# A fused encoder trunk on one core: each block's result rows are written by a transfer on ScalarE's queue instead of GpSimd's

### Which function is being tuned?

```python
def hier_moe(x, norm_g, w_rg, w_re, w_gate, w_up, w_down):   # t = 512 tokens, d = 1024
    h = rms_norm(x, norm_g).reshape(t, d)
    ...
    # top-1 of 4 groups, top-2 of its 8 experts: 1024 (token, expert) pairs over 32 experts
    ...
    def expert_block(args):
        xblk, e = args
        return (jax.nn.silu(xblk @ w_gate[e]) * (xblk @ w_up[e])) @ w_down[e]   # D_EXPERT = 512

    yb = lax.map(expert_block, (xb, block_e)).reshape(buf, d)
    y = jax.ops.segment_sum(yb.astype(jnp.float32) * buf_w[:, None], buf_tok, num_segments=t)
    return x + y.reshape(bsz, s, d).astype(x.dtype)
```

### What does the change do?

ScalarE now issues the write of `yrow` right behind its own copy, after waiting for that copy by `y_done`; GpSimd only adds up the number of blocks, so that it waits for the same count behind the loop. The first 128 rows of zeros, whose landing counts as the first free buffer on `y_out`, are written by ScalarE too, so that all counts of `y_out` come from one queue. Bytes and shapes of the transfers are the same.

```diff
--- before.py
+++ after.py
@@ -534,12 +534,10 @@
             pl.dma_start(out[0], x[0]).then_inc(x_kept, 16)
 
             zero = rot[:, :, :].rearrange("p a t -> p (a t)")
-            for i in range(MAXBLK * BLK // P):
-
-                pl.dma_start(ybuf[i * P:(i + 1) * P, :], zero).then_inc(y_out if i == 0 else zero_out, 16)
+            for i in range(1, MAXBLK * BLK // P):
+                pl.dma_start(ybuf[i * P:(i + 1) * P, :], zero).then_inc(zero_out, 16)
             cnt = pl.alloc_register("pl_blocks")
             pl.reg_mov(cnt, 0)
-            glob = pl.alloc_register("pl_row")
             with pl.Fori(0, DEPTH) as l:
                 def W(s, per, c):
                     pl.wait_ge(s, l * per + c)
@@ -579,17 +577,9 @@
                 pl.wait_ge(zero_out, 16 * (MAXBLK * BLK // P - 1))
                 W(routed, 1, 1)
                 pl.sem_inc(passed_pl, 1)
-                pl.reg_mov(glob, 0)
                 with pl.Fori(0, NE) as e:
                     nb = pl.value_load(nblk[0:1, bass.ds(e, 1)], min_val=1, max_val=8)
-                    with pl.Fori(0, nb):
-                        c = pl.snap(cnt)
-                        g = pl.snap(glob)
-                        pl.wait_ge(y_done, c + 1)
-                        pl.dma_start(ybuf[bass.ds(g * BLK, BLK), :].rearrange("r (h c) -> h r c", h=2), yrow)\
-                            .then_inc(y_out, 16)
-                        pl.reg_add(cnt, cnt, 1)
-                        pl.reg_add(glob, glob, 1)
+                    pl.reg_add(cnt, cnt, nb)
                 c = pl.snap(cnt)
                 pl.wait_ge(y_out, c * 16 + 16)
                 pl.sem_inc(passed_pl, 1)
@@ -901,11 +891,13 @@
                 .then_inc(const_in, 16)
             ac.dma_start(cst[:, 0:P], consts[:, 0:P]).then_inc(const_in, 16)
             ac.wait_ge(ms_in, 3)
+            ac.dma_start(ybuf[0:P, :], rot[:, :, :].rearrange("p a t -> p (a t)")).then_inc(y_out, 16)
             ac.sem_inc(row_done, 1)
             cnt = ac.alloc_register("ac_blocks")
             prep = ac.alloc_register("ac_prepared")
             ac.reg_mov(cnt, 0)
             ac.reg_mov(prep, 0)
+            glob = ac.alloc_register("ac_row")
             with ac.Fori(0, DEPTH) as l:
                 def W(s, per, c):
                     ac.wait_ge(s, l * per + c)
@@ -1078,6 +1070,7 @@
                     ac.reg_add(prep, prep, 1)
 
                 take_rows()
+                ac.reg_mov(glob, 0)
                 with ac.Fori(0, NE) as e:
                     nb = ac.value_load(nblk[0:1, bass.ds(e, 1)], min_val=1, max_val=8)
                     with ac.Fori(0, nb):
@@ -1088,7 +1081,12 @@
                         ac.wait_ge(y_full, c + 2)
                         ac.wait_ge(y_out, c * 16 + 16)
                         ac.activation(yrow, bank[4][:, :], ACT.Copy).then_inc(y_done, 1)
+                        g = ac.snap(glob)
+                        ac.wait_ge(y_done, c + 1)
+                        ac.dma_start(ybuf[bass.ds(g * BLK, BLK), :].rearrange("r (h c) -> h r c", h=2), yrow)\
+                            .then_inc(y_out, 16)
                         ac.reg_add(cnt, cnt, 1)
+                        ac.reg_add(glob, glob, 1)
 
 
         @block.vector
```

### What does the profiler show before the change?

How to read it: one execution, slowest core, us unless ns; L and a number is a source line. 1 busy time by engine, 2 the same in 40 slices (tenths; PEclk the granted TensorE clock), 3 DMA queues, 4 the chain that set the end, 5 groups by cost and what they waited for, 6 DMA issues and landing times.

```text
span 2433.5 us, 31574 instructions
## 1 busy us (share of the span) xinstructions
PE 2171.8 (89%) x10294; PEld 1269.3 (52%) x10295; DVE 899.2 (37%) x1744; ACT 697.3 (29%) x1189; POOL 232.0 (10%) x227
## 2 busy tenths in 40 slices
PE   5989999999799898989479899899997998989893
PEld 4767667788533333333156676677885333333331
DVE  4775464435411111111248654744454111111112
ACT  4336543232211111111134365432322111111110
POOL 2050031000000000000101400410000000000001
PEclk9989999999899999999779899999998999999997
DMA  9522011135399999999811221121353999999995
GB/s 292 219 70 70 35 70 70 70 112 178 137 381 391 390 390 393 390 390 393 289 44 70 70 70 38 67 72 67 139 180 130 390 391 393 390 392 392 390 391 196
DMA packets 264013, 547.66 MB, mean 225 GB/s; under 512 B 43936, under 2 KB 46176, under 8 KB 263760
## 3 DMA queue, kind: packets, MB, share of 16 engines
q1 hardware_dynamic: 221856, 497.06, 55.0%
q0 software_dynamic: 41824, 49.32, 6.4%
q10 hardware_dynamic: 240, 0.09, 0.0%
HBM read 511.87 MB, written 36.44 MB: 225 GB/s over the span
## 4 chain that ended last, share of the span: by engine, by line
PE 78%; DVE 10%; issue 6%; ACT 4%; DMA 2%; POOL 0%; DVEq 0%; ACTq 0%; POOLq 0%
PE bank L800 31%; PE bank L873 19%; PE bank L843 10%; PE bank L890 9%; PE bank L852 2%; ACT hT L1077 2%; PE bank L701 2%; DVE ring_r L1152 2%; DVE S L1246 2%; PE bank L712 1%; DVE rr L1142 1%; PE bank L668 1%; PE bank L682 1%; DVE rr L1273 1%; DVE small L1242 1%
## 5 line engine op out<-in xcount | busy, mean ns | idle before, releaser
L800 PE MATMUL bank<-hT_r,ring_r 128*128 128x512 f32 x1632 | 549.7, 411 | 13.8 <-DVE ring_r L1152 7.7
L800 PEld LDWEIGHTS bank<-hT_r,ring_r 128*128 128x128 f32 x1632 | 320.4, 196 | 100.8 <-DVE ring_r L1152 20.3
L800 PE MATMUL bank<-X_r,ring_r 128*128 128x512 f32 x816 | 328.9, 403 | 0.0
L873 PE MATMUL bank<-ring,hT 128*64 128x512 f32 x1024 | 236.7, 616 | 37.1 <-issue 35.2
L1375 DVE TENSOR_TENSOR hT<-hT,bank 128x256 f32<-128x256 f32 x64 | 26.9, 421 | 644.6 <-ACT hT L1086 644.6
L1152 DVE TENSOR_TENSOR ring_r<-ring,ring_r 128x1024 fp32r<-128x1024 f32 x166 | 204.2, 1236 | 144.7 <-ACT ring_r L948 137.7
L843 PE MATMUL bank<-hn,PT 128*64 128x512 f32 x1056 | 242.9, 600 | 7.9 <-DVE PT L1350 7.9
L873 PE MATMUL bank<-mix,hT 128*64 128x512 f32 x1024 | 226.2, 594 | 20.6 <-issue 20.6
L948 ACT ACTIVATE ring_r<-ring 128x1024 fp32r<-128x1024 f32 x166 | 173.0, 1052 | 58.3 <-PE bank L800 35.1
L873 PEld LDWEIGHTS bank<-ring,hT 128*64 128x64 f32 x1024 | 84.0, 142 | 187.2 <-issue 187.2
L800 PEld LDWEIGHTS bank<-X_r,ring_r 128*128 128x128 f32 x816 | 160.4, 197 | 35.5 <-issue 3.6
(11 more groups left out here) (195 smaller groups left out, 2506.2 us busy)
## 6 DMA issues: line engine op xcount, KB each, us to landing
mix<-in_w_up SPq DMA_DIRECT2D x32, 2048.0 KB, 22.8
mix<-in_w_gate SPq DMA_DIRECT2D x32, 2048.0 KB, 18.8
ring<-in_w_up SPq DMA_DIRECT2D x32, 2048.0 KB, 22.5
ring<-in_w_gate SPq DMA_DIRECT2D x32, 2048.0 KB, 18.6
ring<-in_w_down SPq DMA_DIRECT2D x32, 2048.0 KB, 19.9
mix<-in_w_down SPq DMA_DIRECT2D x32, 2048.0 KB, 20.2
ring<-in_w_in SPq DMA_DIRECT2D x28, 2048.0 KB, 8.3
results_by_slot<-hT POOLq DMA_DIRECT2D x64, 256.0 KB, 12.3
```

The lines of the kernel that those rows point to most:

```text
L800: ins = pe.matmul(ps[:, :], stationary, moving, start=first and j == 0, stop=last and j == 2)
L873: ins = pe.matmul(bank[2][BLK * h:BLK * (h + 1), :], xTe[:, k % 4, k // 4, :], gate_up[p][:, :, o:o + F // 2], start=(k == 0), stop=(k == ...
```

### What were the times without the change?

| | |
|---|---|
| time, median of 3 runs | 2434.32 us (2429.94 to 2438.51) |
| span of the profiled execution | 2433.5 us |
| TensorE busy | 2171.8 us (89%) |
| VectorE busy | 899.2 us (37%) |
| ScalarE busy | 697.3 us (29%) |
| GpSimd busy | 232.0 us (10%) |
| memory traffic, mean | 547.66 MB, 225 GB/s |
| queue of SyncE's loads (q1) | 497.06 MB, 55.0% of 16 engines |
| queue of GpSimd's transfers (q0) | 49.32 MB, 6.4% |
| queue of ScalarE's transfers (q10) | 0.09 MB, 0.0% |

### Faster or slower?

New time over old: 1.1058, so slower.

The changed kernel took 2690.89 us (median of 4 runs, 2689.70 to 2691.11) against 2434.49 us (2429.94 to 2438.51) before: ratio 1.1058, 95% interval 1.1042 to 1.1075. It is 256 us slower, 64 blocks times 4.0 us.

What follows compares the result with a forecast made beforehand. Memory engines were taken to set the pace in the expert loop, unchanged; the two loop ends gave 2 x (0.5 + 2.75) = 6.5 us less, ScalarE's issues and the zero block +0.5 us: net -6, 2428 us, range 2408 to 2446.

Steps and rivals of the forecast that it cites:

- inside the loop nothing changes, as a block's bytes stay the same: Expert loop: memory engines set the pace and a block's reads and writes stay the same, so no change expected.
- the forecast's stretch: 1960 to 2399 us of the kernel before: memory engines busy 1.02 of it at 380 GB/s.
- The way to slower that was named: Expert loops: ScalarE's write queues behind SyncE's loads; landing over 16 us stretches blocks, 2450 to 2498 us; slower 0.20.
- The issue on ScalarE: Expert loop: 32 issues per layer within ScalarE's 6 us slack; with the early zero block, together +0.5 us.
- The end of each loop: Each layer's end, where the gather waits for the last write: 0.5 + 2.75 us less, 6.5 us over both.
- The hand-over: Loop end, from ScalarE's copy to the issue of the write: from 0.7 to about 0.2 us.
- the landing to 6.5 us: Loop end, last write's landing: from 9.25 to about 6.5 us, called half of the way to the fastest, 4.3 us.

### Why was the prediction wrong?

The forecast was 2428 us, 6 us less; measured were 2690.89 us against 2434.49 us, 256 us more (ratio 1.1058, 1.1042 to 1.1075).

**The main cause.** The write of a block's rows has 2 as its slowest dimension (two halves of the row, then 64 rows) and runs on two of the 16 DMA engines, on either queue: one alone showed a DMA share of 12.2% on GpSimd's queue and of 12.8% on ScalarE's, where two are 12.5%. Successive writes on GpSimd's queue land on different engines, and on ScalarE's queue always on the same two: in quiet memory two of 2048 KB took 48.8 us at a share of 0.24 from GpSimd and 80.0 us at 0.12 from ScalarE. Each weight load of 2048 KB ends only when its share on those two engines has landed (a load ends in 16 small packets; in the changed kernel the 16th comes 2.6 us behind the 14th in the median), and TensorE waits for it. With the same bytes written by ScalarE in two transfers, one for each half of the columns, so that all 16 engines share each, the 16th comes 0.44 us behind the 14th and the kernel took 2411.71 us (ratio 0.9911 to the kernel before): the whole slowdown was gone. How the writes on GpSimd's queue spread within the loop was not traced: a run with seven small transfers behind each, meant to bring them onto the same engines, took 2439.67 us, but in quiet memory such transfers did not bring them there.

The bytes on the busiest engine give the time of a block. Weights are 3 x 2048 KB over 16 engines, 393 KB (in thousands of bytes) on each; a write of 262 KB adds half of itself to each of two engines, or a sixteenth to all. The block's time is the distance between first and last write of the second loop over 31.

| kernel | KB on the busiest engine | us for a block | GB/s on it | time, us |
|---|---|---|---|---|
| two writes of 16 engines, ScalarE | 410 | 16.23 | 25.2 | 2411.71 |
| before, GpSimd (if spread evenly) | 410 | 16.45 | 24.9 | 2434.49 |
| ScalarE, two engines, half of each result row | 459 | 18.22 | 25.2 | 2537.15 |
| changed, ScalarE | 524 | 20.62 | 25.4 | 2690.89 |

In quiet memory the two engines together wrote 51 GB/s (eight writes from ScalarE with nothing beside them), 25.5 each. One rate within 3% explains all four, that of the kernel before under the even spread that its row assumes. In the profiled executions the whole span lost 254 us, 123 of them up to the start of the second loop's writes (1889.8 to 2012.7 us).

**The step that failed: inside the loop nothing changes, as a block's bytes stay the same.** It was right that the DMA engines set the pace there (share 1.02, 380 GB/s, hardly a wait of SyncE for slots), but it took 16 engines as one pool. The sum of the bytes did stay (547.66 and 547.42 MB), and the rate in the loop fell from 391 to 312 GB/s (380 in the forecast's stretch, which took in the end of the loop) with SyncE waiting for slots even less (4.2 and 0.2 us in 500 us). That a mean share of 1.02 leaves no idle engine was the very reason to ask where the moved bytes go. The reshaped pattern with h=2 stood in the diff, and the lone last write of the kernel before, 256 KB in 9.07 us, gives 29 GB/s, where 16 engines moved 391 GB/s: the narrow write could be seen beforehand. The Trainium skill (page DMA: Bandwidth & Descriptors, section Why a DMA increments its semaphore by 16 and not by 1) states both halves of the cause: the number of engines goes by the slowest dimension, and below 16 a transfer from ScalarE takes the lowest-numbered ones each time, while GpSimd's cursor goes round. The traces agree with the first (12.2% and 12.8% of 16 engines for a lone write, 2 small packets at its end on ScalarE's queue) and with fixed against changing engines (0.12 against 0.24); which numbers they have no trace here shows.

**The way to slower that was named.** The forecast named a landing over 16 us, which would stretch every block through the one result buffer, at 2450 to 2498 us. The landing did rise, from 12.4 to 19.5 us. But ScalarE waited less for the buffer than before (55.0 us in the whole kernel, against 82.6), and with half of each result row written the landing was still 18.7 us while 154 us of the loss were gone. So the long landing goes with the busy pair and is not the cause; what waited was TensorE, for weights: 121.6 and 106.2 us ahead of the gate and up product (from its two sets of slots), 37.1 and 20.6 before.

**The issue on ScalarE.** The room for it was judged rightly: it takes 1.02 us for each block, and with two issues of 0.49 us for each block the kernel was faster than before. TensorE's clock fell too, 0.98 to 0.90 granted in the loop, and its busy time for the gate and up product rose from 463 to 548 us; but that came with its waits for weights, and SyncE's missing waits for slots say that hardly a load was held up by it. With the write spread over 16 engines it was 1.00.

**The end of each loop.** Expected were 3.25 us less in each layer. The hand-over took about 0.2 us instead of 0.7 in both, as forecast. The last write took 7.76 us instead of 9.07 in the second layer and 8.81 instead of 9.21 in the first, so the gain was 1.8 and 0.9 us. The forecast took the landing to 6.5 us, called half of the way from 9.25 to the fastest of 4.3 us; half of the way is 6.8. Either was too much for two engines; spread over 16, the last transfer took 2.23 us.

### What carries over to other kernels?

Where loads keep all DMA engines busy, ask of each transfer how many engines carry it and whether they are the same ones each time: a write of 4% of the bytes on a fixed pair cost 10.6%. Look at the outermost dimension on both sides of a transfer, above all when it moves from GpSimd's queue to ScalarE's: with 2 there the write ran on two engines, as two transfers with 64 on both sides it ran on all. Here the uneven load showed in a mean DMA share that fell from 1.05 to 0.87 while the loading queue hardly waited and TensorE waited for loads. A transfer that runs alone shows its engines by its share.

### What did the runs show of the hardware that had not been expected?

- Two queues chose engines differently for transfers of one form: eight writes of 256 KB took 21.8 us from GpSimd, at 98 GB/s, and 44.0 us from ScalarE, at 48 GB/s and a share of 0.13.
- With the block's rows written from ScalarE as two transfers of 64 rows each, all engines at work, the kernel was 0.9% faster than the one before (0.9892 to 0.9930): 396 GB/s in the loop against 391 over the same 1960 to 2360 us, a last transfer of 2.23 us against a last write of 9.07, and no wait of ScalarE for the buffer. The last write on GpSimd's queue also had 528 packets, 464 of them under 512 bytes, against 160 for a block here. How much each gives was not taken apart.
- Seven transfers of 128 bytes between two writes of 2048 KB from GpSimd did not bring them onto the same engines (share 0.24 with and without them).
- One engine wrote 25.5 GB/s in packets of 2048 bytes, eight of 256 KB, and 27 GB/s in the two of 2048 KB (54 GB/s for the pair of engines).
